# VectorE's dots ahead of the gates, ScalarE's diagonals one step later, in a decoder's expert retrieval

## The chip, the cores and the metric

The kernel runs on one core of one Trainium2 chip. The metric is the time of one execution on the device in microseconds (us), the median of three runs. A core has five engines that run their own instruction streams and wait for one another through semaphores: TensorE (PE; its weight loads are shown apart as PEld), VectorE (DVE), ScalarE (ACT), GpSimd (POOL) and SyncE (SP). DMA transfers are issued from SP, POOL and ACT.

## The reference, cut to what matters

Two layers of a decoder trunk. Each has a mixer (gated DeltaNet and sliding-window attention) and then a retrieval of single-neuron experts. The change lies in the retrieval alone:

```python
def _peer(h, wq, sub_keys, u_tab, v_tab):       # cut
    ...                                           # two top-16 of product keys, then 16 of 256 pairs, for 8 heads
    eidx = ...reshape(T, PK_HEADS * PK_TOPK)      # 128 experts per token
    gate = jax.nn.softmax(top_s, axis=-1).reshape(T, PK_HEADS * PK_TOPK)
    def block(args):                              # 128 tokens
        xt, it, gt = args
        a = jnp.einsum('td,tkd->tk', xt, u_tab[it])       # a dot per token and expert, D = 1024
        a = jax.nn.gelu(a, approximate=False) * gt
        return jnp.einsum('tk,tkd->td', a, v_tab[it])
```

`u_tab` and `v_tab` have 16384 rows of 1024 float32 in each layer. 512 prompt tokens and 8 x 4 sample tokens go through it.

## The kernel before, in words

**Units.** The work is cut into ten units: two layers, each with four tiles of 128 prompt tokens and one tile that holds the sample tokens. A unit's dense work (projections, DeltaNet, attention, output projection, query, top-k) is written for each engine as a sequence of named seams: `norm1 conv0 conv1 conv2 hswq hz hmisc` for the head of the unit, then `swq z misc qkv qk decay kk half0 ... level6 ks rhs sup0..3 state scores softmax pv wo norm2 wq0..wq3 keys`; the top-k ends beside the next unit's head.

**Rounds and steps.** The retrieval is cut into 544 rounds (`ROUNDS`): a round takes two of a token's experts (G = 2), for 128 tokens; a sample tile has 16 rounds and a prompt tile 64. Every engine calls `step(i)` for round i at the same seam (table `due`), after that seam's dense work: one to three steps a seam, and only steps after the last unit's dense work (`closing`, 24 of them). Nothing reorders an engine's instructions at run time: their order is that of the program.

**A round through the engines.**

- POOL gathers two blocks of 128 rows from `peer_u` into `ubuf` (L593) and, six gathers later, two from `peer_v` into `vbuf` (L602); each block has 512 KB. `ubuf`, `vbuf`, `a4` and `diag` are rings of R = 4 rounds. In POOL's one sequence the two kinds alternate. A `u` gather of round i waits for the dots of round i - 4, a `v` gather for the add of round i - 4 (`v_acc`).
- DVE (`step`, L1243) takes the two dots of 128 x 1024 with `h2` (L1253, each followed by the read of its accumulator), into `a4[.., 0, ..]`.
- ACT (`step`, L812) takes their gelu (L817) into `a4[.., 1, ..]`.
- DVE (`gated`, L1204) multiplies with the softmax gates (L1208) into `a4[.., 2, ..]` and raises `ag_sb`.
- ACT (`diagonals`, L803) waits for `ag_sb` and for the add of round i - 4, and scales the identity with each of the two columns (L809) into `diag`.
- PE (`add`, L1541) multiplies diagonal and `vbuf` into the sums `ACC` (L1554 and L1556; L1560 in sample tiles). PE's step i does `add(i - 3)` (LAG = 3).

So the order inside a step was: DVE `gated(i - 1)`, then the dots of i; ACT `diagonals(i - 1)`, then the gelu of i; PE `add(i - 3)`.

Of the kernel before, what the change touches and what calls it, by code (L numbers as in the profile page):

```python
# [85 lines left out]
ROUNDS = [(u, k) for u in range(L * UNITS) for k in range(SG if u % UNITS == TILES else PG)]  # L86
# [44 lines left out]
def trunk(nc, ins, outs):  # L131
    with ExitStack() as ctx:
# [194 lines left out]
        def closing(step, final):  # L327

            for i in range(DUE[-1], len(ROUNDS)):
                step(i)  # L330
                if i - DUE[-1] in (3, 5, 7):
                    final((i - DUE[-1] - 3) // 2)

        def place(u):
            return *divmod(u, UNITS), u % UNITS == TILES
# [271 lines left out]
        def _(act):  # L607
# [184 lines left out]
            def store(u):  # L792

                layer, tile, batch = place(u)
                waiter(act, u)("x_out", 1)
                act.sem_inc(settled, 1)
                dst = outs["y"][tile] if u >= DUES - 2 else outs["xbuf"][layer + 1, tile]
                act.dma_start(dst, xp[:]).then_inc(s["x_stored"], 16)

            def final(n):  # L800
                act.wait_ge(fin_sq, n + 1)
                A.activation(ss, ss, ACT.Sqrt).then_inc(fin_root, 1)

            def diagonals(i):
                pick = sel if place(ROUNDS[i][0])[2] else ident
                act.wait_ge(ag_sb, i + 1)
                act.wait_ge(v_acc, (i + 1) * G)
                for j in range(G):
                    last = A.activation(diag[:, i % R, j, :], pick[:], ACT.Copy, scale=a4[:, i % R, 2, j:j + 1])  # L809
                last.then_inc(diag_sb, 1)  # L810

            def step(i):  # L812
                u, k = ROUNDS[i]
                if i:
                    diagonals(i - 1)
                act.wait_ge(dots, i + 1 + R)
                A.activation(a4[:, i % R, 1, :], a4[:, i % R, 0, :], ACT.Gelu).then_inc(gelu_sb, 1)  # L817
                if k == LAG and u == DUES - 1:
                    final(TILES - 1)
                if k == LAG + 2 and u:  # L820
                    store(u - 1)

            act.wait_ge(const_in, 32)
            act.wait_ge(sel_in, 32)
            program(head, body, tail, step, lambda: iter(()))
            closing(step, final)
            diagonals(len(ROUNDS) - 1)
            final(TILES)
            store(DUES - 1)

# [2 lines left out]
        def _(dve):  # L833
# [370 lines left out]
            def gated(i):  # L1204

                u, k = ROUNDS[i]
                dve.wait_ge(gelu_sb, i + 1)
                V.tensor_tensor(a4[:, i % R, 2, :], a4[:, i % R, 1, :], gates[:, u % 2, G * k:G * k + G],  # L1208
                                ALU.mult).then_inc(ag_sb, 1)
# [14 lines left out]
            def finish(u):  # L1224

                wait = waiter(dve, u)
                groups = sum(1 for owner, k in ROUNDS if owner <= u)
                dve.wait_ge(v_acc, SLOTS_UV + G * groups)
                wait("xp_in", 32)
                V.tensor_tensor(g2p[:, 0:512], ACC[0][:], g2p[:, 0:512], ALU.mult)  # L1230
                if place(u)[2]:
                    last = V.tensor_tensor(g2p[:, 512:1024], ACC[1][:], g2p[:, 512:1024], ALU.mult)
                else:
                    for rows, other in ((LOWER, UPPER), (UPPER, LOWER)):
                        last = V.tensor_tensor(g2p[rows, 512:1024], ACC[1][other, :], g2p[rows, 512:1024], ALU.mult)
                last.then_inc(acc_free, 1)
                dve.wait_ge(acc_free, u + 1)
                last = V.tensor_tensor(xp[:], xp[:], g2p[:], ALU.add)
                if u >= DUES - 2:
                    link(last)  # L1240
                    last = rms(TILES - 1 + u - (DUES - 2), xp[:])
                last.then_inc(s["x_out"], 1)

            def step(i):
                u, k = ROUNDS[i]
                if k == 0 and place(u)[2]:
                    dve.wait_ge(bounce_in, 16 * 12 * (u // UNITS + 1))
                if i:
                    gated(i - 1)
                for j in range(G):  # L1250
                    dve.wait_ge(u_in[i % R * G + j], (i // R + 1) * 16)
                    row = ubuf[:, i % R, j, :]
                    last = V.tensor_tensor_reduce(row, row, h2s[u], 1.0, 0.0, ALU.mult, ALU.add, a4[:, i % R, 0, j:j + 1])  # L1253
                last.then_inc(dots, 1)
                if k == LAG and u:
                    finish(u - 1)

            dve.wait_ge(const_in, 32)
            program(head, body, tail, step, modulation)
            closing(step, final)  # L1260
            gated(len(ROUNDS) - 1)
            finish(DUES - 1)
# [432 lines left out]
```

## Time and profile before

| | |
|---|---|
| median of three runs | 3971.82 us (3970.77 to 3975.22) |
| profiled execution, its own time | 3978.8 us |
| span of its instructions | 3976.9 us |
| PE / PEld busy | 2948.0 / 1625.5 us |
| DVE busy | 2618.5 us |
| ACT busy | 1077.9 us |
| POOL busy | 2335.3 us |
| moved by DMA | 1501.41 MB, mean 378 GB/s |

The profiled execution is one run; its span is the time from its first to its last instruction. Busy time is the union of an engine's instructions, without those that only wait, branch or issue. A row of the trace ends in square brackets with the engine's idle time before the instruction and what ended it.

### The profile page before, as it was taken

The page shows a single profiled execution, that of the slowest core. Times are in us where ns is not written, and L with a number is a line of the kernel's source. Part 1 is how long each engine was busy: PE and PEld are TensorE (multiplying, and loading weights), DVE is VectorE, ACT ScalarE, POOL GpSimd, SP SyncE. Part 2 cuts the span into 40 slices and gives each one's busy share as a digit, 9 for nine tenths or more (in the row PEclk, how much of TensorE's full clock was granted, in tenths as well). Part 3 has the DMA queues.
Part 4 walks back from the last instruction along what each step waited for, and adds up shares of the span by engine and source line. Part 5 has one row for each costly group of instructions (what it writes and reads, how often), then busy time and mean ns, then how long its engine had stood idle before and what let it go on. Part 6 is the DMA issues. An engine that isn't in the chain of part 4 may idle for free.

```text
span 3976.9 us, 52575 instructions
## 1 busy us (share of the span) xinstructions
PE 2948.0 (74%) x18620; PEld 1625.5 (41%) x18620; DVE 2618.5 (66%) x6286; ACT 1077.9 (27%) x2664; POOL 2335.3 (59%) x2248
## 2 busy tenths in 40 slices
PE   4786779669868777795797768766977697677656
PEld 3455337235433635362364325423542354243402
DVE  0338667865865786577657665876587658765764
ACT  0213232422322241324222222332233221413121
POOL 0104764775576466446744775577557764775565
PEclk7897889789887888797898889878986888787858
DMA  7958999999999999999999999999999999999998
GB/s 274 363 211 345 409 404 407 391 398 404 398 374 390 372 390 348 369 411 361 397 386 332 396 397 415 398 405 395 405 405 399 403 389 385 388 373 395 351 346 326
DMA packets 361218, 1501.41 MB, mean 378 GB/s; under 512 B 45390, under 2 KB 47822, under 8 KB 341724
## 3 DMA queue, kind: packets, MB, share of 16 engines
q0 software_dynamic: 321568, 1203.39, 78.1%
q1 hardware_dynamic: 37948, 289.41, 18.2%
q10 hardware_dynamic: 1440, 5.24, 0.3%
q8 instruction: 148, 2.42, 0.2%
q14 instruction: 114, 0.93, 0.1%
HBM read 1477.56 MB, written 22.35 MB: 377 GB/s over the span
## 4 chain that ended last, share of the span: by engine, by line
PE 30%; DVE 26%; DMA 20%; issue 10%; POOL 8%; ACT 4%; SPq 1%; DVEq 0%; POOLq 0%; ACTq 0%
DMA vbuf<-in_peer_v,idxs 11%; DVE ubuf L1253 9%; PE ACC L1554 7%; DMA ubuf<-in_peer_u,idxs 5%; PE B L1532 4%; POOL ubuf L593 4%; POOL vbuf L602 4%; PE B L1516 4%; PE B L1323 3%; DMA W<-in_w_big 2%; PE ACC L1560 1%; PE B L1503 1%; PE B L1298 1%; PE B L1330 1%; DVE J L1105 1%
## 5 line engine op out<-in xcount | busy, mean ns | idle before, releaser
L1554 PE MATMUL ACC<-vbuf,diag 64*64 64x512 f32 x4096 | 1241.6, 720 | 581.2 <-DMA vbuf<-in_peer_v,idxs 465.1
L593 POOL DMA_INDIRECT ubuf<-in_peer_u,idxs x1088 | 1164.5, 1070 | 859.9 <-issue 361.0
L602 POOL DMA_INDIRECT vbuf<-in_peer_v,idxs x1088 | 1137.4, 1045 | 529.5 <-issue 313.8
L1253 DVE CUSTOM_DVE_ANT_0 ubuf<-ubuf,h2p 128x1024 f32<-128x1024 f32 x960 | 1143.3, 1221 | 178.3 <-DMA ubuf<-in_peer_u,idxs 177.9
L1556 PE MATMUL ACC<-vbuf,diag 64*64 64x512 f32 x4096 | 1241.2, 721 | 0.0
L1554 PEld LDWEIGHTS ACC<-vbuf,diag 64*64 64x64 f32 x4096 | 280.0, 153 | 1290.1 <-issue 547.3
L809 ACT ACTIVATE diag<-ident,a 128x128 f32<-128x128 f32 x1024 | 355.3, 395 | 1068.0 <-DVE a L1208 1003.0
L817 ACT ACTIVATE a<-a 128x2 f32<-128x2 f32 x544 | 110.4, 203 | 824.5 <-DVE a L1253 812.6
L1323 PE MATMUL B<-hT,W 128*128 128x128 f32 x2560 | 310.7, 285 | 26.3 <-DMA W<-in_w_big 22.0
L1323 PEld LDWEIGHTS B<-hT,W 128*128 128x128 f32 x2560 | 303.8, 200 | 59.0 <-DMA W<-in_w_big 26.7
L1532 PEld LDWEIGHTS B<-hT,W 128*128 128x128 f32 x2560 | 291.3, 193 | 32.4 <-issue 27.5
L1532 PE MATMUL B<-hT,W 128*128 128x128 f32 x2560 | 298.6, 278 | 0.7 <-issue 0.7
L1556 PEld LDWEIGHTS ACC<-vbuf,diag 64*64 64x64 f32 x4096 | 275.2, 153 | 0.0
L1208 DVE TENSOR_TENSOR a<-a,gates 128x2 f32<-128x2 f32 x544 | 86.5, 159 | 190.4 <-ACT a L817 186.4
L1253 DVE CUSTOM_DVE_ANT_0 ubuf<-ubuf,hz 128x1024 f32<-128x1024 f32 x128 | 153.5, 1222 | 42.3 <-DMA ubuf<-in_peer_u,idxs 42.1
L1560 PE MATMUL ACC<-vbuf,diag 128*128 128x512 f32 x256 | 127.9, 647 | 51.0 <-DMA vbuf<-in_peer_v,idxs 28.8
L1516 PE MATMUL B<-W,hT 128*128 128x512 f32 x320 | 143.7, 608 | 0.0
L999 DVE TENSOR_TENSOR uT<-uT,B 128x512 f32<-128x512 f32 x50 | 34.4, 688 | 156.8 <-PE B L1397 156.6
L1100 DVE MAX8 v<-J 128x8 f32<-128x128 f32 x160 | 35.0, 280 | 147.4 <-ACT J L788 147.1
L817 ACT ACT_TABLE_LOAD x96 | 123.2, 1283 | 1.7
L543 POOL DMA_DIRECT2D ubuf<-in_w_ada x16 | 8.7, 546 | 169.7 <-PE ACC L1282 168.9
L1560 PEld LDWEIGHTS ACC<-vbuf,diag 128*128 128x128 f32 x256 | 50.3, 206 | 127.6 <-issue 107.6
(274 smaller groups left out, 3656.1 us busy)
## 6 DMA issues: line engine op xcount, KB each, us to landing
W<-in_w_big SPq DMA_DIRECT2D x110, 2048.0 KB, 10.9
ubuf<-in_w_ada POOLq DMA_DIRECT2D x16, 2048.0 KB, 11.7
ubuf<-in_peer_u,idxs POOLq DMA_INDIRECT x1088
vbuf<-in_peer_v,idxs POOLq DMA_INDIRECT x1088
vbuf<-in_w_ada POOLq DMA_DIRECT2D x8, 2048.0 KB, 13.3
W<-in_w_misc SPq DMA_DIRECT2D x10, 1056.0 KB, 8.3
dram_xbuf<-x SPq DMA_DIRECT2D x10, 512.0 KB, 6.8
xp<-dram_xbuf POOLq DMA_DIRECT2D x10, 512.0 KB, 6.8
```

The source lines that it names most:

```text
L593: g.indirect_dma_start(out=ubuf[:, i % R, e % G, :], out_offset=None, in_=ins["peer_u"], in_offset=off).then_inc(u_in[e % SLOTS_UV], 16)
L602: g.indirect_dma_start(out=vbuf[:, v // G % R, v % G, :], out_offset=None, in_=ins["peer_v"], in_offset=off).then_inc(v_in[v % SLOTS_UV], 16)
L809: last = A.activation(diag[:, i % R, j, :], pick[:], ACT.Copy, scale=a4[:, i % R, 2, j:j + 1])
L817: A.activation(a4[:, i % R, 1, :], a4[:, i % R, 0, :], ACT.Gelu).then_inc(gelu_sb, 1)
L1208: V.tensor_tensor(a4[:, i % R, 2, :], a4[:, i % R, 1, :], gates[:, u % 2, G * k:G * k + G], ALU.mult).then_inc(ag_sb, 1)
L1253: last = V.tensor_tensor_reduce(row, row, h2s[u], 1.0, 0.0, ALU.mult, ALU.add, a4[:, i % R, 0, j:j + 1])
L1323: last = T.matmul(B[2 + i][:, P * j:P * j + P], blocks(u, c)[:, j, k, :], hT[:, k, :], start=(k == 0), stop=(k == KC - 1))
L1516: last = T.matmul(B[i][:], hT[:, k, :], cols(u, f"wo{i}")[:, k, :], start=(k == 0), stop=(k == KC - 1))
L1532: last = T.matmul(B[(4, 5, 0, 1)[i]][:, P * j:P * j + P], blocks(u, f"wq{i}")[:, j, k, :], hT[:, k, :], start=(k == 0), stop=(k == KC - 1))
L1554: T.matmul(ACC[0][rows, :], diag[rows, i % R, j, rows], vbuf[rows, i % R, j, 0:512], start=first, stop=done, skip_group_check=True)
L1556: last = T.matmul(ACC[1][other, :], diag[rows, i % R, j, rows], vbuf[rows, i % R, j, 512:1024], start=first, stop=done, skip_group_check=True)
L1560: last = T.matmul(ACC[c][:], diag[:, i % R, j, :], vbuf[:, i % R, j, 512 * c:512 * c + 512], start=first, stop=done, skip_group_check=True)
```

## The change

DVE's step now takes the two dots of round i first and then `gated(i - 1)`. ACT's step now makes the diagonals of round i - 2 instead of i - 1, and two rounds of diagonals are left behind the last step instead of one. PE's and POOL's code is the same. No instruction of the retrieval is added or removed.

```diff
             def step(i):
                 u, k = ROUNDS[i]
-                if i:
-                    diagonals(i - 1)
+                if i > 1:
+                    diagonals(i - 2)
                 act.wait_ge(dots, i + 1 + R)
                 A.activation(a4[:, i % R, 1, :], a4[:, i % R, 0, :], ACT.Gelu).then_inc(gelu_sb, 1)
...
             closing(step, final)
-            diagonals(len(ROUNDS) - 1)
+            for i in range(len(ROUNDS) - 2, len(ROUNDS)):
+                diagonals(i)
...
-                if i:
-                    gated(i - 1)
                 for j in range(G):
                     dve.wait_ge(u_in[i % R * G + j], (i // R + 1) * 16)
                     row = ubuf[:, i % R, j, :]
                     last = V.tensor_tensor_reduce(row, row, h2s[u], 1.0, 0.0, ALU.mult, ALU.add, a4[:, i % R, 0, j:j + 1])
                 last.then_inc(dots, 1)
+                if i:
+                    gated(i - 1)
                 if k == LAG and u:
                     finish(u - 1)
```

On DVE, in seams `swq` and `z` of a prompt unit, where the short convolution (L925 to L928) stands around the steps, the program before reads as follows (in brackets the semaphores an instruction waits for).

```order
L928 TENSOR_TENSOR qkvT<-qkvT,J 128x1536 [waits dve_order]
L1208 TENSOR_TENSOR a<-a,gates 128x2 [waits gelu_sb]
L1253 ISA ubuf,a<-ubuf,h2p 128x1024 [waits u_in2]
L1253 ISA a 128x1
L1253 ISA ubuf,a<-ubuf,h2p 128x1024 [waits u_in3]
L1253 ISA a 128x1
L1208 TENSOR_TENSOR a<-a,gates 128x2 [waits gelu_sb]
L1253 ISA ubuf,a<-ubuf,h2p 128x1024 [waits u_in4]
L1253 ISA a 128x1
L1253 ISA ubuf,a<-ubuf,h2p 128x1024 [waits u_in5]
L1253 ISA a 128x1
L1208 TENSOR_TENSOR a<-a,gates 128x2 [waits gelu_sb]
```

At the same place of the changed program (its lines are one further up to the step, and one less for the dots):

```order
L929 TENSOR_TENSOR qkvT<-qkvT,J 128x1536 [waits dve_order]
L1252 ISA ubuf,a<-ubuf,h2p 128x1024 [waits u_in2]
L1252 ISA a 128x1
L1252 ISA ubuf,a<-ubuf,h2p 128x1024 [waits u_in3]
L1252 ISA a 128x1
L1209 TENSOR_TENSOR a<-a,gates 128x2 [waits gelu_sb]
L1252 ISA ubuf,a<-ubuf,h2p 128x1024 [waits u_in4]
L1252 ISA a 128x1
L1252 ISA ubuf,a<-ubuf,h2p 128x1024 [waits u_in5]
L1252 ISA a 128x1
L1209 TENSOR_TENSOR a<-a,gates 128x2 [waits gelu_sb]
```

Each product with the gates has moved behind one more pair of dots. Between two pairs of one seam there still stands one product, but it is that of the round before the first of the two pairs; before, it was that of the first pair itself. On ACT the sequence of operations reads the same inside the program (two diagonals, then a gelu, at each step), with diagonals of one round earlier.

## Rows read from the trace of the kernel before

**Rows 1.** The page: span, busy time of each engine, chain that ended last, by engine.
```profile
span 3976.9 us, 52575 instructions
...
PE 2948.0 (74%) x18620; PEld 1625.5 (41%) x18620; DVE 2618.5 (66%) x6286; ACT 1077.9 (27%) x2664; POOL 2335.3 (59%) x2248
...
PE 30%; DVE 26%; DMA 20%; issue 10%; POOL 8%; ACT 4%; SPq 1%; DVEq 0%; POOLq 0%; ACTq 0%
```

**Rows 2.** Busy time by stretch; last columns granted PE clock, DMA share, GB/s.
```profile
350.00:3950.00 3600.00, 2699.65 (x17034) 1456.44 (x17030) 2482.64 (x5914) 1011.43 (x2537) 2296.67 (x2184) 0.84 1.00 388
2250.00:2350.00 100.00, 67.98 (x472) 30.80 (x476) 61.39 (x116) 19.28 (x61) 77.44 (x77) 0.91 1.02 405
...
1550.00:1700.00 150.00, 110.63 (x673) 62.77 (x673) 80.41 (x144) 37.40 (x100) 78.31 (x76) 0.80 0.92 347
1750.00:1850.00 100.00, 70.43 (x464) 39.83 (x463) 83.00 (x210) 32.88 (x71) 59.76 (x62) 0.84 0.95 363
2000.00:2200.00 200.00, 165.87 (x938) 104.95 (x937) 138.90 (x394) 53.93 (x121) 93.53 (x90) 0.91 0.94 362
...
3650.00:3850.00 200.00, 129.84 (x785) 59.53 (x784) 131.30 (x386) 36.52 (x99) 104.81 (x104) 0.76 0.93 351
```

**Rows 3.** Groups by line and form: busy us, mean ns | idle before them.
```profile
L1253 DVE CUSTOM_DVE_ANT_0 ubuf<-ubuf,h2p 128x1024 f32<-128x1024 f32 x960 | 1143.3, 1221 | 178.3 <-DMA ubuf<-in_peer_u,idxs 177.9
```

**Rows 4.** Who waited for whom, whole span: us in total, times, longest.
```profile
ACT diag L809 <- DVE a L1208: 1038.4, 408, 15.0
...
DVE ubuf L1253 <- DMA ubuf<-in_peer_u,idxs: 220.0, 160, 8.3
...
PEld ACC L1554 <- ACT diag L809: 200.7, 69, 11.1
...
DVE a L1208 <- ACT a L817: 186.4, 267, 11.1
...
PE ACC L1554 <- ACT diag L809: 83.7, 22, 10.2
```

**Rows 5.** The same view, stretch 1550 to 1700.
```profile
DVE a L1208 <- ACT a L817: 13.8, 9, 10.3
```

**Rows 6.** The same view, stretch 1750 to 1850.
```profile
DVE a L1208 <- ACT a L817: 5.4, 6, 2.8
```

**Rows 7.** The same view, stretch 2000 to 2200.
```profile
DVE a L1208 <- ACT a L817: 21.2, 10, 11.1
```

**Rows 8.** The same view, stretch 3650 to 3850.
```profile
DVE a L1208 <- ACT a L817: 10.0, 15, 4.8
```

**Rows 9.** Timeline at seam z of the sixth unit: start, us, engine, line, operation.
```profile
1829.04 1.22 DVE L1253 CUSTOM_DVE_ANT_0 ubuf<-ubuf,h2p 128x1024 f32<-128x1024 f32 x1
...
1831.35 0.08 DVE L1253 DVE_READ_ACCUMULATOR2_ANT a<- 128x1 f32 x1
...
1832.71 1.28 ACT L817 ACT_TABLE_LOAD   x1
...
1834.24 0.16 DVE L1208 TENSOR_TENSOR a<-a,gates 128x2 f32<-128x2 f32 x1 [2.81 <-ACT a L817]
```

**Rows 10.** Timeline in the last unit's top-k.
```profile
3758.18 1.11 PE L1554 MATMUL ACC<-vbuf,diag 64*64 64x512 f32 x1 [10.25 <-ACT diag L809]
...
3759.60 0.08 DVE L1253 DVE_READ_ACCUMULATOR2_ANT a<- 128x1 f32 x1
...
3759.95 0.16 DVE L1208 TENSOR_TENSOR a<-a,gates 128x2 f32<-128x2 f32 x1 [0.27 <-ACT a L817]
...
3760.49 1.57 POOL L593 DMA_INDIRECT ubuf<-in_peer_u,idxs  x1 [5.08 <-PE ACC L1556]
...
3777.10 0.94 POOL L602 DMA_INDIRECT vbuf<-in_peer_v,idxs  x1 [0.30 <-PE ACC L1556]
```

**Rows 11.** Timeline of the closing steps.
```profile
3926.26 1.23 DVE L1253 CUSTOM_DVE_ANT_0 ubuf<-ubuf,h2p 128x1024 f32<-128x1024 f32 x1 [8.26 <-DMA ubuf<-in_peer_u,idxs]
...
3942.96 1.95 PE L1560 MATMUL ACC<-vbuf,diag 128*128 128x512 f32 x4 [0.65 <-DMA vbuf<-in_peer_v,idxs]
```

## The prediction, on record before the changed kernel ran

> **What bounds the kernel now.** I read the page first, for the engines and the chain that ended last; then busy time by stretch, for what the DMA engines did; then the waits, for what each step of a round waits for; and then the timeline at three places. On the page no compute engine is full: PE is busy for 74% of the span, DVE for 66%, ACT for 27%, and the chain that ended last changes hands (PE 30%, DVE 26%, DMA 20%) [rows 1]. The stretches say why. From 350 to 3950 us the DMA engines' share is 1.00 at 388 GB/s; in the fullest stretch that I picked it is 1.02 at 405 GB/s [rows 2]. So the gathers and weight loads are the floor of nine tenths of the run, and an engine's waiting costs time only where it leaves the DMA engines short of work. By the share, what is missing over those 3600 us is (1.02 - 1.00) x 3600 = 72 us. Most of it lies in four stretches: (1.02 - 0.92) x 150 = 15 us, 0.07 x 100 = 7, 0.08 x 200 = 16 and 0.09 x 200 = 18, together 56 us [rows 2]. That leaves 16 us for all the rest. The shares are rounded to 0.01, and 0.005 of 3600 us is 18 us, so the 72 may be 54 or 90.
>
> What the change aims at is one wait: DVE's product with the gates waits for ACT's gelu 267 times, 186.4 us in all [rows 4]. It stands ahead of a pair of dots, which with the products done would have had its data. One such place in full: the second dot's accumulator is read at 1831.35 us, ACT then still has its table load (from 1832.71, 1.28 us) ahead of the gelu, and the product starts at 1834.24 after 2.81 us of idle DVE [rows 9]. The small ones look like the one at 3759.95: 0.27 us between a dot and its own gelu's return [rows 10].
>
> **What the change does, part by part.**
>
> DVE, the wait. The product of the round just taken moves behind the next pair of dots. A pair takes 2.39 us (from 1829.04 to the end of the accumulator read, 1831.35 + 0.08) [rows 9], so a wait of up to 2.39 us is covered, and a longer one shrinks by 2.39. Most are 0.27 us and vanish. In the four stretches DVE waits 13.8, 5.4, 21.2 and 10.0 us for the gelu, and the longest single waits there are 10.3, 2.8, 11.1 and 4.8 us [rows 5 to 8]. Cutting just those down by one pair leaves 13.8 - 7.9 = 5.9, 5.4 - 0.4 = 5.0, 21.2 - 8.7 = 12.5 and 10.0 - 2.4 = 7.6, together 31 us that can be removed, of 50.4. The other 186.4 - 50.4 = 136 us lie in stretches that have only 16 us of room between them: there DVE, no longer waiting for ACT, will wait for the landing of `u` rows, for which it waits 220.0 us already [rows 4]. The closing steps show it at its plainest: the dot at 3926.26 had stood 8.26 us for its landing, the add at 3942.96 waited for its `vbuf` [rows 11]. There the change is worth nothing. The ceiling is so 31 + 16 = 47 us.
>
> How much of the ceiling comes through? The four stretches' room is not DVE's alone; PE's order and ACT's other work hold gathers back too. Nothing in the trace splits it by cause exactly. The nearest row is DVE's share of the chain that ended last, 26% [rows 1]: 0.26 x 47 = 12 us. The bounds of this term are 0 (the DMA engines are never short because of these waits) and 47.
>
> DVE, the dots' own time. The same 1221 ns each [rows 3], the same number of products: nothing.
>
> ACT. The same instructions, diagonals of one round earlier. Its wait for the product, 1038.4 us in 408 times [rows 4], mostly goes away, since that product is now a pair of dots old when ACT asks for it. But ACT gains nothing by that: behind the diagonals stands a gelu that waits for dots. The table loads stay where they are, because diagonals and gelu alternate as before. What covers the work is ACT's idle time; 27% of the span is its busy share [rows 1].
>
> PE and POOL. Their programs stay, but a round's diagonals come later: behind one more pair of dots (2.39 us) and one ACT step. PE's step i adds round i - 3, whose diagonals ACT now makes in its step i - 1, no longer in i - 2. In the full stretches that costs nothing, because there the add waits for its rows of `v`, which land long after the dots. The cover ends where the add starts on its diagonals, as at 3758.18 in the last unit's top-k, after 10.25 us of idle PE [rows 10]. What is late next is then the `v` slot. The gather into the first slot of that round starts at 3777.10 [rows 10], 18.9 us after the add began, so a delay of 2.6 us (pair, product, wait) is swallowed; POOL is at that point held by the dots: its `u` gather starts at 3760.49, 0.81 us behind the end of the accumulator read (3759.60 + 0.08), though the row names PE [rows 10]. I charge 3 us once, for the first rounds, where no round is ahead: 2.39 for the pair and the rest for two diagonals. Bounds: 0, and the slower rival's price.
>
> Sum: -12 + 3 = -9 us. The profiled execution took 3978.8 us, span 3976.9 [rows 1], which is 7.0 above the median of the runs shown; with -9 it would be 3969.8, and the median 3971.8 - 9 = 3962.8, say 3963.
>
> **A rule against it.** Where a dot has to wait for its landing, the product of the round before now stands behind it, although its own operands are ready; DVE waits so 160 times, 220.0 us in all [rows 4]. The Trainium skill, "TensorE: Matmul & The Clock Gate", section "Architectural detail: the array is 16× 32×32, not 1× 128×128", says that the queues of ACT and DVE are strictly first in, first out, so that nothing passes a waiting dot. If every such wait were handed on to an add, the change would cost up to 220 us instead of gaining 9. The trace agrees that DVE keeps its order, but shows the add waiting for a later landing yet: the dot of 3926.26 and the add of 3942.96 [rows 11] are of the same round, 16.7 us apart.
>
> **Rivals.**
>
> *No change.* The removed wait turns up whole as waiting for `u`. For it: the DMA share of 1.00, the small room outside four stretches. Only the 0.27 us waits in the last unit's top-k count, fifteen waits of 10.0 us in all, 4.8 for one of them [rows 8]; seven or eight of 0.27 us make -2 us, 3970.
>
> *Much faster.* The room is larger than the share says. By bytes, 388 against 405 GB/s is 4.2% of 3600 us, 151 us [rows 2], and then the 31 us and more of the rest count in full: -30 to -47, 3925 to 3942. Against it: the packets are not all alike, and a share of 1.00 means that the engines had work. The Trainium skill, "DMA: Bandwidth & Descriptors", section "Specifications", gives 435 GB/s as the ceiling of the 16 engines; by that, an estimate, the room would be 11% of the 3600 us, near 390 us. No stretch that I read comes near it.
>
> *Slower.* The late product, not the gelu, is what somebody waits for. Place: the ends of the units, where DVE does top-k between single steps and PE's adds start on their diagonals. PE stands there 22 times for 83.7 us, its weight loads 69 times for 200.7 us [rows 4]. If each of these 91 grows by 2.6 us, that is 237 us; what counts is the part that the `v` slot's slack doesn't swallow. It cancels the gain from 4 of the 91 on (9 : 2.6 is 3.5), and the kernel is slower by 0.2% from 7 on (17 : 2.6 is 6.5). With one in ten uncovered: 9 x 2.6 = +23, less the 9 gained, 3986.
>
> **How the numbers follow.** A measurement of this kernel can tell about 0.2%, 8 us, from no change. The forecast, a gain of 3 to 20 us with 9 as its middle, has 0.50; about two thirds of that, 0.33, lies beyond 8 us. No change has 0.21, much faster 0.15, slower 0.14. So faster 0.33 + 0.15 = 0.48, within 0.2% 0.17 + 0.21 = 0.38, slower 0.14. The forecast's own range is 3952 to 3969. The range of 8 in 10 takes in half of the much faster case (down to 3940) and the near part of the slower one (up to 3982); outside are about 0.08 and 0.10.
>
> **What the changed profile would show.** The product's wait for the gelu falls from 186.4 to under 40 us, and what is left are long ones, behind ACT's dense work. ACT's diagonals wait under 300 us for the product, not 1038.4. DVE's wait for `u` landings grows from 220.0 to over 280. The DMA share in the four stretches rises by 0.01 or 0.02. PE's wait for diagonals grows from 83.7, to no more than 150. The prediction is wrong if DVE's wait for landings stays at 220 and the span falls by more than 30 us (the room was larger), or if POOL's waits for adds grow along with PE's wait for diagonals (the slack was smaller).

## The result, and the profile after

The changed kernel takes 4017.34 us (median; 4007.65 to 4031.76), the kernel before on the same chip 3975.22. The ratio is 1.011, with a 95% interval from 1.0089 to 1.013: **1.1% slower, some 44 us**, where 9 us of gain had been forecast.

The page and the stretches of the changed kernel, which answer to [rows 1, 2]; the profiled execution took 4031.76 us, the longest of the seven.

```profile
span 4029.9 us, 52575 instructions
...
PE 2960.0 (73%) x18620; PEld 1628.2 (40%) x18620; DVE 2604.9 (65%) x6286; ACT 1032.8 (26%) x2664; POOL 2407.1 (60%) x2248
...
DVE 27%; PE 26%; DMA 21%; issue 11%; POOL 10%; ACT 4%; SPq 1%; DVEq 0%; POOLq 0%; ACTq 0%
```

```profile
350.00:3950.00 3600.00, 2671.42 (x16929) 1444.95 (x16928) 2444.00 (x5864) 958.92 (x2508) 2327.96 (x2144) 0.84 0.99 382
1550.00:1700.00 150.00, 105.73 (x623) 61.05 (x624) 82.58 (x150) 34.64 (x99) 89.19 (x85) 0.77 0.94 355
1750.00:1850.00 100.00, 82.20 (x596) 54.69 (x594) 84.31 (x271) 25.19 (x62) 50.81 (x55) 0.90 0.97 383
2000.00:2200.00 200.00, 166.17 (x1042) 108.49 (x1035) 132.36 (x390) 50.99 (x133) 95.76 (x94) 0.89 0.95 370
2250.00:2350.00 100.00, 67.56 (x426) 30.51 (x425) 63.98 (x123) 21.24 (x68) 78.40 (x73) 0.91 1.00 387
...
3650.00:3850.00 200.00, 143.46 (x908) 74.06 (x908) 131.25 (x386) 43.18 (x126) 111.62 (x111) 0.77 0.95 364
```

Three things stand out. In the four thin stretches the DMA share is up by 0.01 or 0.02, as forecast. (The stretches are fixed in time, and the changed kernel runs late: the product that started at 1834.24 us before [rows 9] starts at 1869.54 now. So a stretch doesn't hold quite the same work.) In the fullest stretch it has fallen, from 1.02 at 405 GB/s to 1.00 at 387, and over the whole from 388 to 382 GB/s. And POOL, whose program was not touched, is busy for 72 us more (2335.3 to 2407.1), with the same 2248 instructions.

Who waited for whom in the changed kernel (total, times, longest), against [rows 4]:

```profile
ACT a L817 <- DVE a L1252: 1885.5, 437, 15.3
...
DVE ubuf L1252 <- DMA ubuf<-in_peer_u,idxs: 414.4, 275, 8.3
...
PEld ACC L1555 <- ACT diag L809: 310.6, 96, 11.2
PE ACC L1555 <- ACT diag L809: 220.1, 51, 9.6
...
DVE a L1209 <- ACT a L817: 35.0, 20, 7.4
```

VectorE hardly waits for the gelu any more, and ScalarE's diagonals no longer wait for the product: their 1038.4 us became waits of the gelu for dots, which were 812.6 us before. The same two places as in [rows 9, 11], in the changed kernel's timeline: the same product at the seam, which still waits, now 0.54 us, and the closing dot that stands 8.31 us for its landing as it did before.

```profile
1869.54 0.16 DVE L1209 TENSOR_TENSOR a<-a,gates 128x2 f32<-128x2 f32 x1 [0.54 <-ACT a L817]
...
3978.66 1.23 DVE L1252 CUSTOM_DVE_ANT_0 ubuf<-ubuf,h2p 128x1024 f32<-128x1024 f32 x1 [8.31 <-DMA ubuf<-in_peer_u,idxs]
```

So the change did what it says. What it cost stands in the groups by line: the two groups of gather issues, of the kernel before and then of the changed one (busy us, mean ns, then idle time before them).

```profile
L593 POOL DMA_INDIRECT ubuf<-in_peer_u,idxs x1088 | 1164.5, 1070 | 859.9 <-issue 361.0 <-DVE a L1253 312.3 <-PE ACC L1556 183.9
L602 POOL DMA_INDIRECT vbuf<-in_peer_v,idxs x1088 | 1137.4, 1045 | 529.5 <-issue 313.8 <-PE ACC L1556 193.1 <-PE ACC L1560 21.3
```

```profile
L593 POOL DMA_INDIRECT ubuf<-in_peer_u,idxs x1088 | 1206.8, 1109 | 855.3 <-DVE a L1252 439.9 <-issue 358.0 <-PE ACC L1557 55.2
L602 POOL DMA_INDIRECT vbuf<-in_peer_v,idxs x1088 | 1164.9, 1071 | 516.5 <-issue 358.2 <-PE ACC L1557 139.3 <-PE ACC L1561 18.4
```

The same 2176 issues take 39 and 26 ns more each, 70 us in all, while the dots take what they took [rows 3]:

```profile
L1252 DVE CUSTOM_DVE_ANT_0 ubuf<-ubuf,h2p 128x1024 f32<-128x1024 f32 x960 | 1149.1, 1222 | 353.1 <-DMA ubuf<-in_peer_u,idxs 348.7
```

**What holds an issue up.** Undisturbed, an issue takes 0.94 us, and 0.30 us later the next one starts. The timeline of the changed kernel, POOL and VectorE alone, where a pair of dots follows the dense step L1005 and a second pair follows the first:

```profile
482.75 0.69 DVE L1005 TENSOR_TENSOR BT<-uT,masks 128x512 f32<-128x512 f32 x1
483.36 1.22 DVE L1252 CUSTOM_DVE_ANT_0 ubuf<-ubuf,h2p 128x1024 f32<-128x1024 f32 x1
...
483.50 1.88 POOL L593 DMA_INDIRECT ubuf<-in_peer_u,idxs  x1 [0.30 <-issue]
...
484.50 1.22 DVE L1252 CUSTOM_DVE_ANT_0 ubuf<-ubuf,h2p 128x1024 f32<-128x1024 f32 x1
...
485.65 0.15 DVE L1209 TENSOR_TENSOR a<-a,gates 128x2 f32<-128x2 f32 x1
485.69 0.94 POOL L602 DMA_INDIRECT vbuf<-in_peer_v,idxs  x1 [0.31 <-issue]
485.72 1.23 DVE L1252 CUSTOM_DVE_ANT_0 ubuf<-ubuf,h2p 128x1024 f32<-128x1024 f32 x1
...
486.88 1.21 DVE L1252 CUSTOM_DVE_ANT_0 ubuf<-ubuf,h2p 128x1024 f32<-128x1024 f32 x1
486.93 1.97 POOL L593 DMA_INDIRECT ubuf<-in_peer_u,idxs  x1 [0.30 <-issue]
```

The issue of 483.50 starts 0.14 us into the first dot and ends at 485.38; the dot ends at 484.58, 0.80 us earlier. The issue of 485.69 starts just ahead of the next dot and takes its plain 0.94. The one behind it starts at 486.93, 0.05 us into the second dot, and ends at 488.90, again 0.81 behind that dot's end (488.09). This is a law of the trace: of the issues that take more than 0.98 us, 646 before and 661 after, 620 and 640 end within 8 ns of 811 ns behind the end of some VectorE instruction, 422 and 445 of them behind a dot. An issue that starts in a dot (its last 0.13 us, 0.94 - 0.81, left aside) gets no further until the dot ends, and then needs 0.81 us. An issue that starts a little ahead of the dot passes. The edge is sharp: 112 issues of the changed kernel start 0.05 to 0.10 us into a dot, 11 in the kernel before, and none of them passes.

The kernel before at the same kind of place, a dense step, a pair, and a second pair behind it:

```profile
462.17 0.69 DVE L1004 TENSOR_TENSOR BT<-uT,masks 128x512 f32<-128x512 f32 x1
...
462.49 1.18 POOL L602 DMA_INDIRECT vbuf<-in_peer_v,idxs  x1 [0.31 <-issue]
...
462.78 0.15 DVE L1208 TENSOR_TENSOR a<-a,gates 128x2 f32<-128x2 f32 x1
462.85 1.22 DVE L1253 CUSTOM_DVE_ANT_0 ubuf<-ubuf,h2p 128x1024 f32<-128x1024 f32 x1
463.97 0.94 POOL L593 DMA_INDIRECT ubuf<-in_peer_u,idxs  x1 [0.30 <-issue]
463.99 1.24 DVE L1253 CUSTOM_DVE_ANT_0 ubuf<-ubuf,h2p 128x1024 f32<-128x1024 f32 x1
...
465.21 0.94 POOL L602 DMA_INDIRECT vbuf<-in_peer_v,idxs  x1 [0.30 <-issue]
...
465.50 0.16 DVE L1208 TENSOR_TENSOR a<-a,gates 128x2 f32<-128x2 f32 x1 [0.27 <-ACT a L817]
465.58 1.22 DVE L1253 CUSTOM_DVE_ANT_0 ubuf<-ubuf,h2p 128x1024 f32<-128x1024 f32 x1
...
466.45 1.16 POOL L593 DMA_INDIRECT ubuf<-in_peer_u,idxs  x1 [0.30 <-issue]
```

Held by L1004, the issue of 462.49 ends 0.81 us behind it; the next starts 0.02 us ahead of the second dot and passes; the one of 465.21 falls into the wait for the gelu and passes; the one of 466.45 meets the tail of a dot that ends at 466.80, and loses 0.22 us. Four issues with 0.46 us of hold-up; the three of the changed kernel lose 0.94, nothing and 1.03.

With this the effect of the order can be read off. After a hold-up the next issue starts 0.81 + 0.30 = 1.11 us behind the dot's end; after a plain issue it is 0.94 + 0.30 = 1.24 us from start to start. Dots of a pair follow each other by 1.14 us (483.36, 484.50). So an issue that slips in just ahead of the first dot is followed by one just behind the start of the second, which waits for nearly all of it, the worst place of all. I counted the issues that a second dot holds up by over 0.7 us: 20 before, 128 after; 58 of these where the pair follows the pair before directly, 70 behind other work of VectorE. All hold-ups by dots together are 174 us before and 248 after.

The Trainium skill, "SBUF — State Buffer", section "Who interferes with whom", says that a VectorE instruction with two inputs in SBUF contends with a GpSimd instruction that reads SBUF, that one with at most one such input, outside the two-port modes, does not, and that `tensor_reduce` on this chip never does. The dot has two inputs (`u` row and h2) and the issue reads its column of `idxs`. The two traces agree with both halves. I took the issues that start well inside a VectorE instruction of over 0.5 us (0.10 us or more behind its start, 0.25 or more ahead of its end). None of the 589 in a dot passes in its plain time, nor any of the 279 in a TENSOR_TENSOR with both inputs in SBUF; of the 153 in a TENSOR_TENSOR with one input in PSUM (the kernel's `B` and `ACC`) 152 pass, and so do all 22 in a TENSOR_REDUCE. The sums below test it on the dots themselves.

### The profile page after: what moved, and what is told of

Its sections match the earlier page's. It is cut to its first block, busy times and chain, and to the rows that moved or that the text cites. A ratio compares the mean times of both kernels' runs of the same rounds, so it can differ in the third digit from the quotient of the medians.

```text
span 4029.9 us, 52575 instructions
## 1 busy us (share of the span) xinstructions
PE 2960.0 (73%) x18620; PEld 1628.2 (40%) x18620; DVE 2604.9 (65%) x6286; ACT 1032.8 (26%) x2664; POOL 2407.1 (60%) x2248
## 4 chain that ended last, share of the span: by engine, by line
DVE 27%; PE 26%; DMA 21%; issue 11%; POOL 10%; ACT 4%; SPq 1%; DVEq 0%; POOLq 0%; ACTq 0%
DMA vbuf<-in_peer_v,idxs 12%; DVE ubuf L1252 9%; PE ACC L1555 6%; DMA ubuf<-in_peer_u,idxs 6%; POOL ubuf L593 5%; POOL vbuf L602 5%; PE B L1533 4%; PE B L1517 3%; PE B L1324 1%; PE ACC L1561 1%; DVE J L1106 1%; DVE J L1139 1%; DVE J L1143 1%; PE B L1331 1%; PE B L1504 1%
## 5 line engine op out<-in xcount | busy, mean ns | idle before, releaser
L593 POOL DMA_INDIRECT ubuf<-in_peer_u,idxs x1088 | 1206.8, 1109 | 855.3 <-DVE a L1252 439.9
L602 POOL DMA_INDIRECT vbuf<-in_peer_v,idxs x1088 | 1164.9, 1071 | 516.5 <-issue 358.2
L1555 PEld LDWEIGHTS ACC<-vbuf,diag 64*64 64x64 f32 x4096 | 287.1, 155 | 1402.2 <-issue 581.2
L1557 PEld LDWEIGHTS ACC<-vbuf,diag 64*64 64x64 f32 x4096 | 282.2, 155 | 0.0
```

The source lines that it names most:

```text
L593: g.indirect_dma_start(out=ubuf[:, i % R, e % G, :], out_offset=None, in_=ins["peer_u"], in_offset=off).then_inc(u_in[e % SLOTS_UV], 16)
L602: g.indirect_dma_start(out=vbuf[:, v // G % R, v % G, :], out_offset=None, in_=ins["peer_v"], in_offset=off).then_inc(v_in[v % SLOTS_UV], 16)
L1555: T.matmul(ACC[0][rows, :], diag[rows, i % R, j, rows], vbuf[rows, i % R, j, 0:512], start=first, stop=done, skip_group_check=True)
L1557: last = T.matmul(ACC[1][other, :], diag[rows, i % R, j, rows], vbuf[rows, i % R, j, 512:1024], start=first, stop=done, skip_group_check=True)
```

## The experiments

Two theories. **The lock**: dots hold up POOL's issues, and the new order puts more issues under a dot; the gathers come later and the DMA engines run short. **Late diagonals**: the rival of the prediction, PE's adds get their diagonals late and the slots of `v` come free late. What speaks for it is that PE's wait for diagonals grew from 83.7 to 220.1 us. Ratios are to the kernel before on the same chip; 0.1% is 4 us.

**Each half of the change alone.** ScalarE's part on the kernel before (act_only):

```diff
-                if i:
-                    diagonals(i - 1)
+                if i > 1:
+                    diagonals(i - 2)
```

> Only ScalarE is changed: in a step it makes the diagonals of the step but one; VectorE keeps the order of before (product first, then two dots). Theory of the lock (POOL's issue of a gather is held up by VectorE's dots, and the new order of VectorE puts more issues under a dot): no change, within 10 us of before, and the issues keep the means of before, about 1070 and 1045 ns. Theory of the late diagonals (the adds get their diagonals a step later, slots of v come free later): the whole loss, about +40 us, and PE's waits for diagonals of 83.7 us grow beyond 150.

and VectorE's part alone (dve_only), the product moved behind the dots.

> Only VectorE is changed: two dots first, then the product of the step before; ScalarE keeps making the diagonals of the step before, ahead of its gelu. The lock: the whole loss, about +40 us (30 to 55), with issues at means of about 1109 and 1071 ns as in the changed kernel. Late diagonals: about +40 too, since the product that the diagonals need is late by two dots; this run alone does not tell the two apart, only together with the one in which ScalarE alone is changed.

ScalarE's part: 3996.33 us, ratio 1.0056 (1.0037 to 1.0075), issues at 1074 and 1053 ns. VectorE's: 4024.1, ratio 1.0123 (1.0103 to 1.0142), 1083 and 1085 ns. VectorE's order alone makes the whole loss. ScalarE's part costs half a per cent, more than the expectation of the lock allows (10 us) and less than that of late diagonals asks (about 40); PE's wait for diagonals is then 228.0 us, as high as in the changed kernel.

**The lock taken away.** The dot becomes a sum with one input, in both orders (before_sum, after_sum):

```diff
-                    last = V.tensor_tensor_reduce(row, row, h2s[u], 1.0, 0.0, ALU.mult, ALU.add, a4[:, i % R, 0, j:j + 1])
+                    last = V.tensor_reduce(a4[:, i % R, 0, j:j + 1], row, AX, ALU.add)
```

> The kernel before, with each dot (two inputs from SBUF) replaced by a plain sum of the row of u (one input from SBUF, of about the same length): the product with h2 is left out, so the retrieval's scores are other numbers. The lock: the issues fall to means under 990 ns on both lines, since only the two-input steps of the other stages are left to hold them up, and the time falls by 15 to 60 us below before, as the issues run ahead of the DMA engines. Late diagonals: the issue times are no cause; within 10 us of before.

> The changed kernel with the same sums in place of the dots (product with h2 left out). The lock: within 12 us of the kernel before with sums, so that the loss of 42 us is gone with the lock. Late diagonals: about 40 us slower than the kernel before with sums, since the order is still the changed one.

A sum takes 1212 ns, a dot 1221. (Nor has a sum a read of the accumulator behind it, 0.08 us; and the product with h2 is left out, so the scores are other numbers.) With sums, the order of before takes 3925.61 us, 0.9875 (0.9854 to 0.9896), and the changed one 3909.18, 0.9835 (0.9816 to 0.9854). The issues, in the order of before and in the changed one:

```profile
L593 POOL DMA_INDIRECT ubuf<-in_peer_u,idxs x1088 | 1064.4, 978 | 948.2 <-DVE a L1253 354.0 <-issue 343.6 <-PE ACC L1556 248.8
```

```profile
L593 POOL DMA_INDIRECT ubuf<-in_peer_u,idxs x1088 | 1063.7, 978 | 932.6 <-DVE a L1252 512.9 <-issue 345.6 <-PE ACC L1557 72.2
```

This decides the main question: no issue ends 811 ns behind a sum, and without the lock the change is a **gain** of 0.9875 - 0.9835 = 0.4%, 16 us (the slowest run of the changed order is faster than the fastest of the other); with it the change is a loss of 1.1%. PE's wait for diagonals is 209.6 us in the changed order with sums, nearly the 220.1 with dots, so it is not what the loss comes from.

The same with ScalarE's part alone (act_only_sum):

> ScalarE alone changed, with sums of the rows in place of the dots (product with h2 left out). The lock: what ScalarE's change alone costs (0.56%) goes with the lock; within 12 us of the kernel before with sums, 3914 to 3938. Late diagonals: it stays, 3945 or more.

3935.21 us, 0.9912 (0.9888 to 0.9936), 0.37% over the sums in the order of before, against 0.56% with dots. The intervals overlap a little (0.9888 and 0.9896). In us the time lies inside the lock's range (3914 to 3938); against the sums in the order of before it is 15 us more, where that expectation allowed 12. About 15 us of ScalarE's part may so be late diagonals; in the whole change they are paid back, since VectorE's order takes 0.9912 - 0.9835 = 0.8% with sums.

**Where the order spoils it.** My first idea was the gap: before, each pair that follows another directly is set off from it by the wait for the gelu, 0.27 us [rows 10]. Three runs tested that. A filler behind the dots of the changed kernel (gap):

```diff
                 last.then_inc(dots, 1)
+                V.tensor_reduce(junk[:, i:i + 1], h2s[u][:, 0:256], AX, ALU.add)
                 if i:
                     gated(i - 1)
```

> The changed kernel with work added: behind each pair of dots, ahead of the product, VectorE sums 256 columns of h2 (one input from SBUF, some 0.33 us, result used by nobody), 544 times, 180 us more of busy VectorE. The lock: a gather's issue can start in each of these gaps, so it is faster than the changed kernel in spite of the added work, by 15 us or more (below about 4000), with issues below means of 1085 and 1060 ns. Late diagonals, or VectorE as the slow engine: the added work delays dots and products further; no faster than the changed kernel (4017 or more).

the wait for the gelu put back ahead of the dots, `dve.wait_ge(gelu_sb, i)` (gelu_wait):

> The changed kernel with VectorE's wait for the gelu put back ahead of each pair of dots, for the gelu of the round before; the product stays behind the dots and the diagonals are those of the step but one. The lock: the gaps of 0.3 to 0.4 us between pairs are back, so most of the loss goes: within 20 us of before, like the run with ScalarE alone changed. Late diagonals: the loss of 44 us stays, since product and diagonals are as late as in the changed kernel.

and the product of the step but one ahead of the dots, `gated(i - 2)` in place of `gated(i - 1)` in the kernel before, with ScalarE changed (two_back):

> ScalarE as in the changed kernel; VectorE takes the product of the step but one, then its two dots. The wait for the gelu is gone, pairs of dots stand back to back but for the product of some 0.1 us, and the diagonals are hardly later than where ScalarE alone was changed (+25 us against before). The lock: more than that, +35 to +55, with issues at means above 1075 and 1060 ns. Late diagonals: +25 or less.

Measured: gap 4057.91, 1.0212 (1.0184 to 1.024); gelu_wait 4019.75, 1.0113 (1.0088 to 1.0139); two_back 3981.34, 1.0017 (0.9997 to 1.0038). All three the other way round. The idea falls as it stood. Late diagonals don't explain it either, since in two_back PE waits 246.3 us for them. What tells the orders apart is where dots hold issues up. "Direct" is a pair of dots that follows the pair before directly (266 pairs), "behind" one that follows other work of VectorE (278). The first two columns count the second-dot waits of over 0.7 us, the next two add up all hold-ups by dots, in us; then the busy time of all issues, in us, and the ratio:

```
                 long waits          all hold-ups        issues'
                 direct   behind     direct   behind     busy time    ratio
before             12        8         107       67       2301.9      1
act_only           16        9         118       69       2313.8      1.0056
two_back           67       12         126       66       2315.6      1.0017
dve_only           64       61         121      117       2358.9      1.0123
gelu_wait          19       74         122      124       2371.2      1.0113
changed kernel     58       70         127      121       2371.8      1.011
gap                 9       71         121      123       2381.8      1.0212
```

gap and gelu_wait did take away the long waits of the direct pairs, but hardly the hold-ups there: they moved from the second dots to the first (in gelu_wait 84 us of the 122, in the changed kernel 44 of 127). And there is a second place. Where a pair follows other work, the product of 0.15 us stood between in the kernel before. Where it still stands there, the dots of that place hold issues up for 66 to 69 us, and the time is at most 0.6% over that of before; where it has moved, for 117 to 124 us, and the time is 1.1% or more over. The product was a spacer, though a short one. In 133 of those pairs the first dot starts 0.01 to 0.02 us ahead of the end of the last long instruction (over 0.25 us) in the kernel before, and 0.06 to 0.09 us ahead of it in the changed one; the hold-ups of these pairs are 38 us before and 88 after, 50 of the 74 us by which hold-ups grew. The next largest group of that place, 100 pairs whose dots started 0.11 us behind that end and now start 0.03 behind it, has 16 and 20 us. So most of the growth went with some 0.07 us of distance at one kind of place; the spacers below test that.

**A spacer.** A sum of n columns ahead of each pair in the changed kernel, for n of 64, 128 and 256; its result is used by nobody:

```diff
+                V.tensor_reduce(junk[:, i:i + 1], h2s[u][:, 0:64], AX, ALU.add)
                 for j in range(G):
                     dve.wait_ge(u_in[i % R * G + j], (i // R + 1) * 16)
```

> The changed kernel with a spacer: ahead of each pair of dots VectorE sums 64 columns of h2 (one input from SBUF, about 0.21 us, result used by nobody). The theory, after the gap behind the dots brought nothing: what counts is the distance from the end of the last long two-input step to the start of the first dot. An issue that was let go at the end of that step asks again about 1.17 us later; with no distance that falls just behind the start of the second dot and waits for nearly all of it, with 0.1 us it falls into the tail of the first dot. In the traces so far a pair costs the issues 660 to 740 ns at no distance, 130 to 170 ns at 0.10 to 0.15 us, 320 to 370 at 0.25 to 0.4. So: second-dot waits of over 0.7 us fall from over 120 to under 60, issues to means under 1070 and 1050 ns, and the time to below 3990 in spite of 115 us of added VectorE work. If the lock's place does not matter: no faster than the changed kernel, rather 4020 to 4060 as with the gap behind the dots.

> The same with 128 columns (about 0.28 us, the distance some 0.07 us larger). By the theory of the distance the best of the three, or level with 64: issues under 1060 and 1045 ns, time 3950 to 3985. If the place does not matter: 4020 to 4060.

> The same with 256 columns (0.41 us), the same work that behind the dots gave 4058 us. By the theory of the distance: most second-dot waits go (under 40 of over 0.7 us), but each pair then costs the issues some 0.32 us as in the kernel before; 3970 to 4000. If the place does not matter: 4058 again.

64 columns: **3945.37 us, 0.994 (0.9917 to 0.9962)**, with 18 long second-dot waits. 128: 3978.42, 1.0018 (1.0 to 1.0037), 19 of them. 256: 4017.83, 1.0122 (1.0098 to 1.0146), 39. With 544 instructions of 0.21 us added, the changed kernel is 1.7% faster, and faster than the kernel before. The piece of the timeline that answers to the one above, with 64 columns:

```profile
462.99 0.69 DVE L1006 TENSOR_TENSOR BT<-uT,masks 128x512 f32<-128x512 f32 x1
463.41 1.09 POOL L594 DMA_INDIRECT ubuf<-in_peer_u,idxs  x1 [0.30 <-issue]
463.60 0.21 DVE L1250 TENSOR_REDUCE junk<-h2p 128x1 f32<-128x64 f32 x1
463.73 1.22 DVE L1254 CUSTOM_DVE_ANT_0 ubuf<-ubuf,h2p 128x1024 f32<-128x1024 f32 x1
464.80 0.95 POOL L603 DMA_INDIRECT vbuf<-in_peer_v,idxs  x1 [0.30 <-issue]
...
464.87 1.22 DVE L1254 CUSTOM_DVE_ANT_0 ubuf<-ubuf,h2p 128x1024 f32<-128x1024 f32 x1
...
466.06 0.94 POOL L594 DMA_INDIRECT ubuf<-in_peer_u,idxs  x1 [0.31 <-issue]
```

The issue that was held by L1006 is followed by one at 464.80, 0.07 us ahead of the second dot: it passes in 0.95 us. The best of the three is the shortest, not the 128 that I had level with it or ahead, and 256 is worse than expected, though 0.9% better than the same work behind the dots. The issues' busy time explains only part of that (2254.9, 2267.9 and 2315.1 us): with 256 it is that of two_back, at 1.0122 against 1.0017. VectorE's own added time probably costs the rest; no run shows it apart.

**The two places apart, the shortest spacer, and a control.** 64 columns only in the 266 rounds that follow the pair before directly (direct64), only in the other 278 (behind64), in the kernel before ahead of its dots (before_spacer64), and 16 columns everywhere in the changed kernel (spacer16).

> The spacer of 64 columns only in the 266 rounds whose dots follow the product, and so the pair before, directly. In the changed kernel's trace 58 of the 129 second-dot waits of over 0.7 us lie there. If the distance is the cause at both places: those 58 nearly go, the other 71 stay, and the time lies 20 to 45 us below the changed kernel (3972 to 3997). If the gelu's gap that these pairs had before was the whole cause: as good as the spacer everywhere, 3945 to 3955. If it was not the cause: 4010 or more.

> The spacer of 64 columns only in the 278 rounds whose dots follow other work of VectorE (where before the product stood between). If the distance is the cause at both places: the 71 second-dot waits of over 0.7 us there nearly go, the 58 stay; 25 to 50 us below the changed kernel (3967 to 3992). If the product's old place was the whole cause: 3945 to 3955. If not: 4010 or more.

> Control: the spacer of 64 columns in the kernel before, between the product and the dots. If the spacer only mends what the change spoiled: no gain there, since those distances are already 0.1 us or more in most places; 115 us of added VectorE work cost 0 to 35 us, so 3967 to 4005. If a spacer helps any order (the gain has nothing to do with the change): 10 us or more below before.

> The spacer of 16 columns everywhere in the changed kernel (about 0.16 us, 27 us less VectorE work than with 64 columns). 128 and 256 columns cost 33 and 72 us over 64, so less work should gain too, as long as the distance still carries the next issue past the end of the first dot: 3935 to 3950. If 0.16 us is too short, second-dot waits of over 0.7 us come back (over 40 of them) and the time is 3960 or more.

The long waits again direct and behind, and all hold-ups by dots in us:

```
                    time      ratio (95%)                   long waits    hold-ups
direct64          4008.06     1.007  (1.0042 to 1.0097)      19    71     100   120
behind64          3991.93     1.0039 (1.0021 to 1.0056)      73     8     129    61
spacer64          3945.37     0.994  (0.9917 to 0.9962)     11     7      67    60
spacer16          3949.14     0.993  (0.9906 to 0.9955)      10    23      80    64
before_spacer64   4014.53     1.0101 (1.0076 to 1.0127)      14    18     136    77
```

Each partial spacer clears its own place and leaves the other. Against the changed kernel's 1.011 the one behind other work is worth 0.7%, the direct one 0.4%, less than expected and not clear of the noise (the intervals overlap), both together 1.7%. The kernel before gains nothing from a spacer; it loses 1.0%, more than expected, and its hold-ups grow, from 107 to 136 us in the direct place. So a spacer is no good in itself: it depends on where it puts the dots. 16 columns do as well as 64.

**Halves.** The changed kernel with each dot in two halves of 512 columns (after_split), and a sum that joins them:

> The changed kernel with each dot taken in two halves of 512 columns, and a sum of the two halves behind each pair (three more instructions for each round, some 0.3 us more of VectorE). The lock: an issue that meets a dot waits for half the length, and there are twice as many places to slip in; issues at means below 1040 ns on both lines, and faster than the changed kernel by 20 us or more. Late diagonals: more work on VectorE, so no faster than the changed kernel.

3995.34, 1.0052 (1.0031 to 1.0073), issues at 1036 and 1020 ns. With three more instructions in each round on VectorE it is faster than the changed kernel by 0.6%, as it should be if an issue has only half a dot to wait for; halves also change the distances, which this run does not keep apart.

## Why the prediction was wrong

**Right: the wait and where it goes.** The product's wait fell from 186.4 to 35.0 us (forecast: under 40), the long ones shrank by about a pair of dots (2.81 to 0.54 us at the seam, where 2.81 - 2.39 = 0.42 was forecast), the diagonals' wait for the product went, VectorE's wait for landings rose from 220.0 to 414.4 (forecast: over 280), and the four stretches' DMA share rose by 0.01 to 0.02. With the lock taken away the change gives 0.4%, 16 us, inside the forecast's 3 to 20. That speaks for the sign; the size is partly luck, since the 12 us of the sum came from a stand-in (the chain's 26% as the part of the ceiling that comes through), and no run shows that share.

**Wrong: "PE and POOL. Their programs stay".** I followed PE's adds from there, and of POOL only its waits for slots; the duration of its issues I took as fixed. That is the step that failed. The row for it was in the page's groups (1070 and 1045 ns, against 0.94 for a single issue), and I had one long issue in my own rows, 1.57 us at 3760.49 [rows 10], and took that for its length: it ends at 3762.06, 0.81 us behind a dot that ran from 3760.03 to 3761.25. The sum lacked a term of some +60 us: 1.1% with the lock, -0.4% without. The issues grew by 70 us in the traces, in place of the nothing that I had for them.

**Wrong: "the same number of products: nothing".** The product's time is nothing, but its place was not: in the pairs behind other work hold-ups grew from 67 to 121 us when it left, and a spacer there gives 0.7% back. The wait for the gelu, which I counted as pure loss, matters less than I then thought. Without it, but with a product ahead of the dots, the kernel is 0.2% over that of before (two_back); put back ahead of the dots, it brought nothing (gelu_wait). The 0.4% of direct64 is what a spacer does in the direct pairs (hold-ups of 100 us, less than the 107 of before), not what the gap had been worth.

**Wrong: the floor.** "A share of 1.00 means that the engines had work", and 72 us of room. With sums, from 350 to 3850 us:

```profile
350.00:3850.00 3500.00, 2636.80 (x16914) 1424.62 (x16913) 2427.27 (x4799) 1000.08 (x2504) 2082.02 (x2142) 0.84 1.00 393
```

```profile
350.00:3850.00 3500.00, 2618.48 (x16999) 1430.86 (x16996) 2428.92 (x4819) 961.24 (x2525) 2105.32 (x2172) 0.86 1.01 397
```

The order of before moves 393 GB/s at the share of 1.00 that it had at 388 [rows 2], the changed one 397 at 1.01. So 1.00 was not yet the floor. An estimate says why POOL matters there: a round's four gathers, 128 rows of 4 KB each, are 2.1 MB, 5.2 us at 405 GB/s, and their issues without any hold-up take 4 x 1.24 = 4.96 us. That leaves some 0.2 us in a round; hold-ups beyond it can leave the DMA engines short, as far as no gather is queued ahead.

**The slower rival** had the sign and the wrong mechanism. PE's waits for diagonals grew past the 150 us that I had set, to 220.1; but they stay there in the runs that are faster (209.6 with sums, 258.1 with the spacer of 64). The sign set for it beside that, POOL's waits for adds growing along, did not come: in the two groups of issues above they fell, from 183.9 + 193.1 + 21.3 = 398.3 to 55.2 + 139.3 + 18.4 = 212.9 us, and POOL's idle time ahead of the gathers fell from 1389.4 to 1371.8 in all; what grew is the issues. The rule that I held against the forecast, a product behind a dot that waits for its landing, does not carry the loss either: with sums VectorE stands 340.7 us so in the changed order, and the change gains. Whether late diagonals cost the 15 us seen in ScalarE's part with sums is left open, as is how much of the longer spacers' price comes from slots of `u` that VectorE frees later.

## What to carry to other kernels

When instructions move on VectorE, look at POOL's gather issues, not only at who waits for whom: in this kernel their mean duration over the shortest of them was mostly time that VectorE work with two inputs in SBUF took from them, and no wait shows it. A short instruction or a short wait between two long ones can be what lets an issue through; before it is removed, lay both engines' timelines side by side. And a DMA share of 1.00 is no proof of a floor until the engine that issues the transfers has been seen to have time to spare.

## What had not been expected of the hardware

97% of the long issues (640 of 661) end 811 ns, within 8, behind the end of a VectorE instruction, nearly all of them one with two inputs in SBUF; sums of the same length, with one input, do not hold an issue (mean 978 ns against 1109), nor does a TENSOR_TENSOR with one input in PSUM (152 of 153 issues pass). An fp32 dot at 1221 ns for 1024 columns holds an issue as a dense TENSOR_TENSOR on SBUF does. And with issues 1.24 us and dots 1.14 us apart, 0.1 us of distance decides whether an issue waits for a tail of a dot or for nearly the whole of one: 0.21 us of useless work for each pair made the changed kernel 1.7% faster.
